# High weight halves at their own distance from the tokens in each turned stage

## The diff under test

Each high buffer gets 64 elements (256 bytes) more. In a turned group the high half of a tile begins 16, 32 or 48 elements into its buffer, and the tokens begin 0 or 16 elements into `xhl`, by a table of the stage; elsewhere the high half begins at the start of its buffer. The spare room behind the tokens falls from 256 to 64 elements. What lies behind the high buffers in memory moves by 1536 bytes, what lies behind the tokens by 768. The first, straight group of a feed-forward reads the tokens at the stage's distance and the high weights at 0.

```diff
+LINE = 64
+PLACES = dict(ffn00_up=(16, 16), ffn01_up=(0, 48), ffn10_up=(16, 48), ffn11_up=(16, 32), ffn2_up=(16, 16))
...
-        high = [sb(f"high{i}", [P, ROWS * GW], F32R) for i in range(HIGHS)]
+        high = [sb(f"high{i}", [P, ROWS * GW + LINE], F32R) for i in range(HIGHS)]
...
-        tokens = sb("xhl", [P, DC * 2 * SEQ + 256], F32R)
+        tokens = sb("xhl", [P, DC * 2 * SEQ + LINE], F32R)
...
+        def high_cols(t, a, b):
+            gi = tiles[t][0]
+            o = PLACES[groups[gi][0]][1] if gi in turned_nth else 0
+            return high[t % HIGHS][:, o + a:o + b]
...
-                nc.scalar.activation(high[t % HIGHS][:, 0:n], raw[t % RAWS][:, 0:n], ACT.Copy).then_inc(high_ready, 1)
+                nc.scalar.activation(high_cols(t, 0, n), raw[t % RAWS][:, 0:n], ACT.Copy).then_inc(high_ready, 1)
...
-                                high[t % HIGHS][:, 0:n].bitcast(F32), ALU.subtract).then_inc(low_ready, 1)
+                                high_cols(t, 0, n).bitcast(F32), ALU.subtract).then_inc(low_ready, 1)
...
-                            nc.tensor.matmul(o, high[t % HIGHS][:, cols], far[:, k0 + kk, :, :].rearrange("p two t -> p (two t)"), start=(k0 + kk == 0), stop=False)
+                            nc.tensor.matmul(o, high_cols(t, cols.start, cols.stop), far[:, k0 + kk, :, :].rearrange("p two t -> p (two t)"), start=(k0 + kk == 0), stop=False)
...
         class TurnedUp:
-            tokens_at = 16
+
+            @property
+            def tokens_at(self):
+                return PLACES[groups[self.up][0]][0]
```

More of the change, by code:

```diff
@@ L495, in tile_products @@
                     before(k0 + kk, tb)
-                wh = high[t % HIGHS][:, kk * n:(kk + 1) * n]
+                wh = high_cols(t, kk * n, (kk + 1) * n)
                 wl = low[t % RAWS][:, kk * n:(kk + 1) * n]
@@ L531, in turned_products @@
                         if whole:
-                            nc.tensor.matmul(o, high[t % HIGHS][:, cols], far[:, k0 + kk, :, :].rearrange("p two t -> p (two t)"), start=(k0 + kk == 0), stop=False)
+                            nc.tensor.matmul(o, high_cols(t, cols.start, cols.stop), far[:, k0 + kk, :, :].rearrange("p two t -> p (two t)"), start=(k0 + kk == 0), stop=False)
                         else:
-                            nc.tensor.matmul(o[:, 0:SEQ], high[t % HIGHS][:, cols], far[:, k0 + kk, 0, :], start=(k0 + kk == 0), stop=False)
-                            nc.tensor.matmul(o[:, 0:SEQ], high[t % HIGHS][:, cols], far[:, k0 + kk, 1, :], start=False, stop=False)
+                            nc.tensor.matmul(o[:, 0:SEQ], high_cols(t, cols.start, cols.stop), far[:, k0 + kk, 0, :], start=(k0 + kk == 0), stop=False)
+                            nc.tensor.matmul(o[:, 0:SEQ], high_cols(t, cols.start, cols.stop), far[:, k0 + kk, 1, :], start=False, stop=False)
                     for kk in range(kn):
@@ L1449, in channel_rows_pe @@
                     for k in range(DC):
-                        wh = high[t % HIGHS][:, k * n:(k + 1) * n]
+                        wh = high_cols(t, k * n, (k + 1) * n)
                         wl = low[t % RAWS][:, k * n:(k + 1) * n]
```

## The computation

```python
def swiglu(x, w_gate_up, w_down):
    gate, up = jnp.split(x @ w_gate_up, 2, axis=-1)
    return (jax.nn.silu(gate) * up) @ w_down

def _conv_ffn(h, w_up, conv_w, w_down):
    u = h @ w_up
    u = lax.conv_general_dilated(u, conv_w[:, None, :], ...)
    a, b = jnp.split(u, 2, axis=-1)
    return (jax.nn.silu(a) * b) @ w_down
...
D_MODEL, SEQ, D_FF = 1024, 256, 2816
ff = swiglu(rms_norm(h, g[0]), ffn_w_gate_up[i, 0], ffn_w_down[i, 0])
h = h + 0.5 * rms_norm(ff, g[1])
```

## The kernel as it stood

| what | value |
|---|---|
| median of 3 runs | 1602.82 us (1602.61 to 1603.65) |
| the profiled execution, its own time | 1604.11 us |
| its span in the trace | 1602.4 us |
| granted TensorE clock, mean | 1.0 of full speed |
| PE (TensorE matmuls) busy | 1586.0 us, 99% of the span |
| PEld (weight loads, beside the matmuls) | 1347.4 us, 84% |
| DVE (VectorE) busy | 1046.9 us, 65% |
| ACT (ScalarE) busy | 906.5 us, 57% |
| chain of work that ended last | PE 91%, DVE 4%, ACT 2% |

### Its profile

The page is one execution under the profiler, slowest core; times in us unless marked ns, Lnnn a source line. Parts: engine busy times, 40 slices in busy tenths (PEclk is TensorE's granted clock), DMA queues, the critical chain, the costliest instruction groups (busy, mean ns, idle before and its releaser), DMA issues.

```text
span 1602.4 us, 27808 instructions
## 1 busy us (share of the span) xinstructions
PE 1586.0 (99%) x11143; PEld 1347.4 (84%) x11143; DVE 1046.9 (65%) x1600; ACT 906.5 (57%) x1383; POOL 268.1 (17%) x233
## 2 busy tenths in 40 slices
PE   9999999999999999999999999999999999999999
PEld 7888888888888888887777888888887787789987
DVE  6665576766556664588766567665657855769973
ACT  6565455655546654596555456554558632566652
POOL 2221001122101220024131001220040200004320
PEclk9999999999999999999999999999999999999999
DMA  8665565666656666553222348666553313456652
GB/s 281 188 194 187 186 200 179 191 188 194 189 181 203 191 193 191 186 158 94 92 80 89 102 146 231 186 196 190 153 174 109 95 37 93 157 174 189 191 186 91
DMA packets 209250, 261.90 MB, mean 163 GB/s; under 512 B 21803, under 2 KB 145122, under 8 KB 209122
## 3 DMA queue, kind: packets, MB, share of 16 engines
q1 hardware_dynamic: 208834, 259.60, 52.3%
q10 hardware_dynamic: 288, 0.52, 0.1%
HBM read 259.01 MB, written 1.05 MB: 162 GB/s over the span
## 4 chain that ended last, share of the span: by engine, by line
PE 91%; DVE 4%; ACT 2%; issue 1%; DMA 0%; SPq 0%; POOL 0%; DVEq 0%; ACTq 0%
PE acc L499 14%; PE acc L501 14%; PE acc L500 13%; PE acc L532 9%; PE acc L538 6%; PE aux L532 5%; PE tr L532 5%; PE tr L538 3%; PE aux L538 3%; PE acc L534 1%; PE acc L535 1%; PE aux L499 1%; PE aux L501 1%; PE aux L500 1%; DVE low L472 1%
## 5 line engine op out<-in xcount | busy, mean ns | idle before, releaser
L472 DVE TENSOR_TENSOR low<-raw,high 128x1024 fp32r<-128x1024 f32 (+1 forms) x488 | 592.9, 1226 | 346.8 <-ACT high L462 345.9
L462 ACT ACTIVATE high<-raw 128x1024 fp32r<-128x1024 f32 (+1 forms) x488 | 507.9, 1049 | 332.1 <-PE acc L501 170.4
L532 PE MATMUL acc<-xhl,high 128*128 128x512 f32 x640 | 199.0, 392 | 0.0
L499 PE MATMUL acc<-high,xhl 128*128 128x512 f32 (+2 forms) x464 | 190.3, 410 | 1.3 <-DVE low L472 0.5
L499 PE MATMUL acc<-high,hh 128*128 128x512 f32 x472 | 184.9, 392 | 0.0
L501 PE MATMUL acc<-high,hl 128*128 128x512 f32 x472 | 183.8, 389 | 0.0
L500 PE MATMUL acc<-low,hh 128*128 128x512 f32 x472 | 183.7, 389 | 0.0
L501 PE MATMUL acc<-high,xhl 128*128 128x512 f32 (+2 forms) x464 | 178.6, 385 | 0.0
L500 PE MATMUL acc<-low,xhl 128*128 128x512 f32 (+2 forms) x464 | 177.9, 383 | 0.0
L538 PEld LDWEIGHTS acc<-xhl,low 128*128 128x128 f32 x800 | 144.6, 188 | 26.6
L538 PE MATMUL acc<-xhl,low 128*128 128x256 f32 x800 | 158.1, 279 | 0.0
(11 more groups left out here) (526 smaller groups left out, 2730.3 us busy)
## 6 DMA issues: line engine op xcount, KB each, us to landing
raw<-in_ffn_w_gate_up SPq DMA_DIRECT2D x350, 256.0 KB, 3.2
raw<-in_ffn_w_down SPq DMA_DIRECT2D x176, 256.0 KB, 3.0
raw<-in_gdn_w_in SPq DMA_DIRECT2D x96, 256.0 KB, 2.9
raw<-in_ffn_up SPq DMA_DIRECT2D x88, 256.0 KB, 3.2
raw<-in_w_in SPq DMA_DIRECT2D x72, 256.0 KB, 3.0
raw<-in_sc_w_in SPq DMA_DIRECT2D x48, 256.0 KB, 3.1
raw<-in_ffn_down SPq DMA_DIRECT2D x44, 256.0 KB, 3.0
raw<-in_gdn_w_out SPq DMA_DIRECT2D x32, 256.0 KB, 2.9
```

The lines of the kernel that those rows point to most:

```text
L462: nc.scalar.activation(high[t % HIGHS][:, 0:n], raw[t % RAWS][:, 0:n], ACT.Copy).then_inc(high_ready, 1)
L472: nc.vector.tensor_tensor(low[t % RAWS][:, 0:n], raw[t % RAWS][:, 0:n], high[t % HIGHS][:, 0:n].bitcast(F32), ALU.subtract).then_inc(low_r ...
L499: nc.tensor.matmul(o, a, wh, start=(k0 + kk == 0), stop=False)
L532: nc.tensor.matmul(o, high[t % HIGHS][:, cols], far[:, k0 + kk, :, :].rearrange("p two t -> p (two t)"), start=(k0 + kk == 0), stop=False)
```

## Forecast, written ahead of the run

TensorE was taken to bound the kernel by its matmul spacing; 40% of a 10.7 us gap between turned and straight rounds, about 4.3 us, was to be saved, giving 1598.5 us, between 1591 and 1604 us.

## On the chip

The edit hardly moved the run time (+0.29%).

The kernel got slower: 1607.59 us (1607.16 to 1608.09, 6 runs) against 1602.78 us (6 runs) for the kernel before, a ratio of 1.0029 with a 95% interval of 1.0018 to 1.0039. The difference is 4.8 us, and the time lies outside the predicted range of 1591 to 1604 us.

The account below looks back on a forecast made before the run.

Parts of the forecast that it names:

- What bounds the stages: Turned stages: TensorE, busy 1586.0 of 1602.4 us with no matmul waiting, sets the time; matmul spacing counts, which only addresses could change.
- The gap that was to be closed: Turned rounds, 10 and 27 ns slower than straight: 640 and 160 rounds make 10.7 us; 40%, about 4.3 us, taken as gain.
- the yardstick: Straight product: four rounds of three 512-column matmuls start 2.72 us apart, 680 ns per 1536 columns, the rate turned rounds might reach.
- this doubt: Turned stages: part of the excess over straight rounds may come with shorter matmuls rather than addresses; no separate size given.
- The direction: Whole kernel: faster by over 0.2% with chance 0.52, within 0.2% 0.34, slower by over 0.2% 0.14.
- the strongest counter-case: All 800 turned rounds: larger high-buffer stride or a worse pair adds 10 ns each, giving 1611 us; slower by over 0.2%: 0.14.
- The other engines and the straight products: VectorE and ScalarE, 65% and 57% busy, keep slack; straight products still start at each high buffer's head; nothing counted for them.

## Looking back

### Why the prediction was wrong

In what follows a round is one block of 128 weight columns by two slices: two 512-column and two 256-column matmuls in a turned stage, six of 256 columns in the last one, three of 512 columns in a straight product. A tile is four rounds. A pair such as (16,48) is the tokens' and the high weights' distance from the start of their buffers, in elements of 4 bytes, and (16,0) is the old one.

**The main cause.** The change made TensorE read its stationary high weights from other places, and in the second feed-forward the tokens too, and for this the turned rounds take longer, with no wait shown for any of their matmuls. The shares are 0.55, 1.53, 2.28, 0.50 and 0.00 us in the five turned stages, 4.86 us by the trace against 4.8 us measured. With the old pairs in the padded kernel the time was 1602.87 us, that is, the padding is free. With only the high weights put back it was 1603.50 us, and by its trace 1.0 us of the 4.86 us was left, in the second feed-forward, where the tokens had moved; about 3.9 us go with the high weights' places. With only the matmuls' reads of the high weights moved by 48 elements a round took 705 ns, with only ScalarE's and VectorE's accesses moved it took 690 ns: the price arises in TensorE's own reads. In what part of the read path, no run shows.

**What bounds the stages: right.** The prediction said that in the turned stages the spacing of the matmuls counts and not a wait, and that addresses alone could move it. Both profiles have TensorE busy for all of a 110 us window, and 641 against 628 matmuls in it in the third feed-forward.

**The gap that was to be closed: wrong, and this is the step that failed.** The prediction compared rounds by columns: 1536 columns take 680 ns straight, 690 ns turned and 707 ns in the last stage, so 10 and 27 ns a round, together 10.7 us, were taken for a loss to addresses, 40% of it recoverable. What the runs showed in its place: in the first four feed-forwards none of the eight other pairs that were tried beat the old one's 2760 ns a tile; seven took 2773 to 2853 ns, and the eighth, a whole 256 bytes more, 2760 ns again. Tokens 32 or 48 elements on were not tried.

Two things were wrong with the yardstick. The first is that the 680 ns were read in a down product, whose tokens lie in another buffer. In the kernel before, the straight group at the head of the second feed-forward has its tokens 16 elements on, as the turned groups behind it have, and takes 700 ns a round; the change moved these tokens to 0 and the group took 680 ns. At the same place of the tokens the turned rounds, at 690 ns, were not behind the straight ones. The second is that rounds of the same columns differ in their number of matmuls. A straight matmul of 512 columns takes 227 ns (680 / 3), one of 256 columns in the last stage 118 ns (707 / 6), which is more than half; two of each make 689 ns, and the turned round took 690. With the 116 ns (693 / 6) that the last stage reached with another pair the sum is 684 ns, so the count accounts for 4 to 9 of the 10 ns. The prediction named this doubt ("Part of the excess may come with shorter matmuls") and yet still took 40% of the gap for a gain. That the count of matmuls costs this is argued from these rates and not shown by a run of its own.

The Trainium skill ("TensorE: Matmul & The Clock Gate", section "Wait — 56ns, not 53.3ns?") gives columns over 2.4 GHz plus about 2.5 ns from start to start of back-to-back matmuls, so 216 ns for 512 columns; this trace has 227 ns, with a weight load for each, and the trace decides. Over the 640 ns that 1536 columns take by the column term of that page, an estimate, the excess is 13.3 ns for each of three straight matmuls, 12.5 ns for each of four turned ones and 11.1 ns for each of six in the last stage. By this count the last stage looks the best of the three, and yet it is the one that had something to win, so the count does not tell what addresses cost.

**In the last stage there was something to win, but not with the pair of the change.** With (0,48) its rounds took 693 instead of 707 ns, and the stage 1.89 us less. The change gave it (16,16), which left it at 707 ns, and (16,48) left it there too. So about half of the 27 ns a round that the prediction saw there did go with addresses. Whether the tokens' place does it alone was not tried.

**The direction: wrong; the strongest counter-case had the mechanism.** The prediction's other side was that a pair which lies worse against the tokens lengthens each of the 800 rounds by 10 ns and gives 1611 us. The rounds grew by 3, 10, 15, 3 and 0 ns. That the old distance was the best of those tried in the four long stages could not be read from the rows; but a forecast of a gain needed a sign that the old one was bad, and against straight rounds with the same place of the tokens, 700 ns, there was none.

**The other engines and the straight products, both counted at nothing: right for the engines, nearly so for the straight products.** VectorE and ScalarE had room; their splits took 1226 and 1049 ns on average before and after. Straight rounds of the down products took 680 ns before and after, but the one straight group whose tokens moved went from 700 to 680 ns, and the stretch around it got 0.14 us shorter.

### What to carry to other kernels

Where TensorE is busy all the time, compare the starts of matmuls and their count in equal windows. Before calling a rate slow, take as the yardstick a stream with matmuls of the same widths and operands at the same places; even then only a trial tells, as the last stage had the most and narrowest matmuls in a round to explain its 707 ns and still had 1.89 us to give. The places of the stationary and the moving operand, in steps of 64 bytes, are worth up to some 3% of a float32 matmul stream here (2760 to 2853 ns a tile): search them by the trace's tile times, one pair per stage and profile, in more than one execution, since one pair had two rates, and keep what is measured in the whole kernel. The distance between the two places is not enough to go by: (16,0) and (0,48) are the same distance apart modulo 64 elements and took 2760 and 2800 ns. Pad buffers by whole 256 bytes, which was free here.

### What was not expected of the hardware

The places of the weights and of the tokens do not act independently in these traces. Tiles took 2760, 2773, 2787, 2800, 2820, 2827 or 2853 ns by the pair, and moving the high weights 48 elements on cost 60 ns a tile with the tokens at 16 and 13 ns with the tokens at 0. The Trainium skill ("TensorE: Matmul & The Clock Gate", section "Step-by-step: what each phase is for") says that TensorE has two independent read ports and that loading the next weights takes no bandwidth from the running matmul; by that alone one would expect no pair to have a price, and the trace does not agree, by 15 ns in a round of 690 for the pair (16,48) and by up to 23 ns for (0,16).

The rhythm is steady, the same for all tiles of a stage from the fifth on, though six high and ten low buffers rotate under it. Yet one pair, (16,16), ran at 2773 ns a tile in three stages and at 2827 ns in a fourth, and the executions of the kernel with that fourth stage fell into two clusters about 2 us apart. Two steady rhythms for one pair would explain it, but that the fourth stage is special is not ruled out; what picks a rhythm was not tried and stays open, as does the reason why the prices are what they are.
